# Convolution tap weights placed in another buffer and loaded before the attention; the four steps of an attention unit issued in the reverse order

### What is the reference?

```python
n = _rmsnorm(h, norm1_g)
q, k, v, u, g = _project(n, w_in, b_gate)        # one projection; u = ua * sigmoid(ub), g = sigmoid(...)
# attention: 16 heads in 4 groups, window 128, a sink value per head
m = maximum(max(s), sink); e = exp(s - m)
den = sum(e) + exp(sink - m)
ya = (e / den) @ v
# convolution branch: 31 taps per channel over 1,024 channels, LayerNorm, silu, pointwise
c = depthwise_conv(ubuf, conv_w) + conv_b
yc = silu(_layernorm(c)) @ w_conv_o
mix = (g0 * (ya @ w_attn_o) + g1 * yc) @ w_out
h = h + mix
y = _rmsnorm(h + square(relu(_rmsnorm(h, norm2_g) @ w_up)) @ w_down, norm_f_g)
```

### Which lines change?

The tap weights of the blocks 2 to 7 now go into `GATES` (behind the `ua` tiles), and their load is issued with those of the blocks 0 and 1, ahead of the attention; the reloads of the blocks 6 and 7 are gone. Two staging areas that lay there (the tails of u, k and v of the last group) move to `RS` and `TMP`. The store of `u` of the second half is made in two pieces of two blocks. In the attention, a step issues V of unit k-4, Tr of unit k-3, N of unit k-1 and S of unit k, where it was S, N, Tr, V; the sink column is written ahead of all four, under a name of its own.

```diff
-            ut = gtf[:, 3200:3200 + 768].rearrange("p (k c) -> p k c", c=96)
+            ut = RS[:, 0:768].rearrange("p (k c) -> p k c", c=96)
...
-            hs = slice(hf * 4, hf * 4 + 4)
-            dmas("sp", [(uscr[G.g, hs, :, 0:G.UW].rearrange("k p c -> p k c"), G.uT[:, hs, :])],
-                 reads=[f"uT{c}" for c in range(hf * 4, hf * 4 + 4)], writes=[f"us{hf}"], sem=f"d_us{hf}")
+                if m == 3 or m == 1 and hf:
+                    h0, hs = (ch - 1, slice(ch - 1, ch + 1)) if hf else (0, slice(0, 4))
+                    dmas("sp", [(uscr[G.g, hs, :, 0:G.UW].rearrange("k p c -> p k c"), G.uT[:, hs, :])],
+                         reads=[f"uT{c}" for c in range(h0, ch + 1)], writes=[f"us{c}" for c in range(h0, ch + 1)], sem=f"d_us{ch}")
...
-                place("GATES", [("tail", 12800, 19456)])
+                place("TMP", [("tail", 4160, 7744)])
...
             load_wd(0, "wd0")
             load_wd(1, "wd1")
+            place("GATES", [("wdm", 12800, 25088)])
+            wm = gtb[:, 6400:12544].rearrange("p (k a b) -> p k a b", k=6, a=32)
+            dmas("sp", [(wm, wdb[2:8].rearrange("k p a b -> p k a b"))], reads=["wdb"], writes=["wdm"], sem="d_wdm")
             yield
...
-            place("AT", [("wdm", 0, 8192)])
-            wm = AT[:, 0:4096].rearrange("p (k a b) -> p k a b", k=4, a=32)
-            dmas("sp", [(wm, wdb[2:6].rearrange("k p a b -> p k a b"))], reads=["wdb"], writes=["wdm"], sem="d_wdm")
...
-                wk, wv = (f"wd{ch % 2}", wd[ch % 2][:, :, :]) if ch < 2 or ch > 5 else ("wdm", wm[:, ch - 2, :, :])
+                wk, wv = (f"wd{ch}", wd[ch][:, :, :]) if ch < 2 else ("wdm", wm[:, ch - 2, :, :])
...
-                if ch < 2:
-                    load_wd(ch + 6, wk)
...
+                def pre(self):
+                    s2 = self.s2
+                    do("pool", "tensor_copy", ["cst"], [f"sk{s2}"], out=Sp[s2][:, :, 128], in_=nsk[:, self.kv * 4:self.kv * 4 + 4])
+
                 def S(self):
...
-                    do("pool", "tensor_copy", ["cst"], [f"sp{s2}"], out=Sp[s2][:, :, 128], in_=nsk[:, self.kv * 4:self.kv * 4 + 4])
...
                 if k < n:
-                    units[k].S()
+                    units[k].pre()
+                if 0 <= k - 4 < n:
+                    units[k - 4].V()
+                if 0 <= k - 3 < n:
+                    units[k - 3].Tr()
                 if 0 <= k - 1 < n:
                     units[k - 1].N()
-                if 0 <= k - 3 < n:
-                    units[k - 3].Tr()
-                if 0 <= k - 4 < n:
-                    units[k - 4].V()
+                if k < n:
+                    units[k].S()
                 yield
```

More of the change, by code:

```diff
@@ L492, in ub_stage @@
                         glu(G.ub[:, ch, 31:35, :].rearrange("p r b -> p (r b)"), t0, G.T, f"ub{ch}")
-                        glu(ut[:, ch, :], G.T - 96, G.T, "tail")
+                        glu(ut[:, ch, :], G.T - 96, G.T, f"RS{ch // 4}")
                     yield
-            hs = slice(hf * 4, hf * 4 + 4)
-            dmas("sp", [(uscr[G.g, hs, :, 0:G.UW].rearrange("k p c -> p k c"), G.uT[:, hs, :])],
-                 reads=[f"uT{c}" for c in range(hf * 4, hf * 4 + 4)], writes=[f"us{hf}"], sem=f"d_us{hf}")
-            if G.SA:
-                dmas("sp", [(sscr[hs].rearrange("k p c -> p k c"), G.ub[:, hs, :, :].rearrange("p k r b -> p k (r b)"))],
-                     reads=["ubs"] + [f"ub{c}" for c in range(hf * 4, hf * 4 + 4)], writes=[f"ss{hf}"], sem=f"d_ss{hf}")
+                if m == 3 or m == 1 and hf:
+                    h0, hs = (ch - 1, slice(ch - 1, ch + 1)) if hf else (0, slice(0, 4))
+                    dmas("sp", [(uscr[G.g, hs, :, 0:G.UW].rearrange("k p c -> p k c"), G.uT[:, hs, :])],
+                         reads=[f"uT{c}" for c in range(h0, ch + 1)], writes=[f"us{c}" for c in range(h0, ch + 1)], sem=f"d_us{ch}")
+                    if G.SA:
+                        dmas("sp", [(sscr[hs].rearrange("k p c -> p k c"), G.ub[:, hs, :, :].rearrange("p k r b -> p k (r b)"))],
+                             reads=["ubs"] + [f"ub{c}" for c in range(h0, ch + 1)], writes=[f"ss{c}" for c in range(h0, ch + 1)],
+                             sem=f"d_ss{ch}")
             if hf == 1:
                 if G.SA:
-                    dmas("sp", [(u_o[:, :, :], ut)], reads=["tail"], sem="d_o2")
+                    dmas("sp", [(u_o[:, :, :], ut)], reads=["RS0", "RS1"], sem="d_o2")
                 if not G.last:
@@ L511, in kv_stage @@
             place("R2", [("kT", ko, ko + 2 * ks_)] + [(f"v{i}", vo + i * vs_, vo + (i + 1) * vs_) for i in range(nv)])
-            kst = gtf[:, 3968:3968 + 384].rearrange("p (a c) -> p a c", c=192)
-            vst = gtf[:, 4352:4608]
-            vst2 = gtf[:, 4608:4864]
+            kst = tf[:, 1040:1424].rearrange("p (a c) -> p a c", c=192)
+            vst = tf[:, 1424:1680]
+            vst2 = tf[:, 1680:1936]
             s = load_slab()
             if G.SA:
-                place("GATES", [("tail", 12800, 19456)])
+                place("TMP", [("tail", 4160, 7744)])
                 place("MIX", [("KcT", 0, 8192), ("vcb", 8192, 16384), ("vs8", 16384, 20480), ("qc", 20480, 21504)])
@@ L598, in load_x @@
                         pairs.append((XS[i][32 * tap:32 * tap + 32, :, :], src))
-                dmas("sp", pairs, reads=[f"us{ch // 4}"] + ([f"ss{ch // 4}"] if G.SA else []), writes=[f"X{i}"], sem=f"d_X{i}")
+                dmas("sp", pairs, reads=[f"us{ch}"] + ([f"ss{ch}"] if G.SA else []), writes=[f"X{i}"], sem=f"d_X{i}")
             for ch in range(nb):
@@ L689, in att_stage @@
                   + [(f"PT{i}", 4160 + i * 2048, 4160 + (i + 1) * 2048) for i in range(2)])
-            place("TMP", [(f"sp{i}", i * 2064, (i + 1) * 2064) for i in range(2)])
+            place("TMP", [(f"{k}{i}", i * 2064, (i + 1) * 2064) for i in range(2) for k in ("sp", "sk")])
             Sp = [tf[:, i * 516:(i + 1) * 516].rearrange("p (g c) -> p g c", c=129) for i in range(2)]
@@ L747, in S @@
                         do("dve", "tensor_tensor", ["msk", f"sp{s2}"], [f"sp{s2}"], out=sp, in0=sp, in1=mad, op=ALU.add)
-                    do("dve", "tensor_reduce", [f"sp{s2}"], [f"nm{s3}"], out=sm[:, 0, s3, :], in_=Sp[s2], axis=AX.X, op=ALU.min)
+                    do("dve", "tensor_reduce", [f"sp{s2}", f"sk{s2}"], [f"nm{s3}"], out=sm[:, 0, s3, :], in_=Sp[s2], axis=AX.X, op=ALU.min)
                     for g in range(4):
-                        do("act", "activation", [f"sp{s2}", f"nm{s3}"], [f"P{s3}_{g}", f"dn{s3}"], out=Pb[s3][:, g, 0:129],
+                        do("act", "activation", [f"sp{s2}", f"sk{s2}", f"nm{s3}"], [f"P{s3}_{g}", f"dn{s3}"], out=Pb[s3][:, g, 0:129],
                            in_=Sp[s2][:, g, :], func=AF.Exp, scale=-1.0, bias=sm[:, 0, s3, g:g + 1],
@@ L788, in __init__, with pre @@
                     self.s2, self.s3 = k % 2, k % 4
+                def pre(self):
+                    s2 = self.s2
+                    do("dve", "tensor_copy", ["cst"], [f"sk{s2}"], out=Sps[s2][:, 264:265], in_=nsk[:, 16:17])
                 def S(self):
@@ L804, in S @@
                            in1=smk[hs, :], op=ALU.add)
-                    do("dve", "tensor_copy", ["cst"], [f"sp{s2}"], out=Sps[s2][:, 264:265], in_=nsk[:, 16:17])
-                    do("dve", "tensor_reduce", [f"sp{s2}"], [f"nm{s3}"], out=sm[:, 0, s3, 0:1], in_=Sps[s2], axis=AX.X, op=ALU.min)
-                    do("act", "activation", [f"sp{s2}", f"nm{s3}"], [f"P{s3}_{g}" for g in range(4)] + [f"dn{s3}"],
+                    do("dve", "tensor_reduce", [f"sp{s2}", f"sk{s2}"], [f"nm{s3}"], out=sm[:, 0, s3, 0:1], in_=Sps[s2], axis=AX.X, op=ALU.min)
+                    do("act", "activation", [f"sp{s2}", f"sk{s2}", f"nm{s3}"], [f"P{s3}_{g}" for g in range(4)] + [f"dn{s3}"],
                        out=Pb[s3][:, :, :].rearrange("p a b -> p (a b)")[:, 0:265], in_=Sps[s2], func=AF.Exp, scale=-1.0,
```

### What did one profiled run look like?

The page is one execution under the profiler, slowest core; times in us unless marked ns, Lnnn a source line. Parts: engine busy times, 40 slices in busy tenths (PEclk is TensorE's granted clock), DMA queues, the critical chain, the costliest instruction groups (busy, mean ns, idle before and its releaser), DMA issues.

```text
span 3545.8 us, 62090 instructions; the slowest of 8 cores (3528.3 to 3545.8 us)
## 1 busy us (share of the span) xinstructions
PE 3406.3 (96%) x24208; PEld 2202.0 (62%) x24208; DVE 1052.7 (30%) x1963; ACT 825.6 (23%) x1877; POOL 478.2 (13%) x604
## 2 busy tenths in 40 slices
PE   7979999999999989999999999998889999999997
PEld 5546777777776545666666666664556666666664
DVE  2423222222234434132222222345341222222223
ACT  2443132111101444113210111113431132110103
POOL 0112020011012113003001110121130030000003
PEclk9989999999999999999999999999989999999998
DMA  8775786677778375567666666687776575565553
GB/s 173 121 145 104 138 164 125 127 144 149 141 160 188 79 144 104 111 111 146 115 114 129 131 123 112 135 163 126 139 143 130 113 157 120 121 128 105 110 118 91
DMA packets 83262, 460.61 MB, mean 130 GB/s; under 512 B 7552, under 2 KB 39936, under 8 KB 61568
## 3 DMA queue, kind: packets, MB, share of 16 engines
q0 software_dynamic: 27520, 351.48, 55.8%
q1 hardware_dynamic: 55456, 105.17, 10.7%
HBM read 784.43 MB, written 31.49 MB: 230 GB/s over the span
## 4 chain that ended last, share of the span: by engine, by line
PE 87%; DMA 4%; DVE 3%; ACT 3%; issue 2%; POOL 1%; SPq 0%; ACTq 0%; DVEq 0%; POOLq 0%
PE ps L130 87%; DMA AT<-wdb 2%; ACT AT L130 1%; DVE R L130 1%; DMA yT<-R 1%; DVE TMP L130 1%; DMA MIX<-xm 1%; POOL R L130 1%; ACT TMP L130 1%; ACT R L130 0%; DVE sm L130 0%; SPq L130 0%; DVE AT L130 0%; ACT ring L130 0%; ACT GT L130 0%
## 5 line engine op out<-in xcount | busy, mean ns | idle before, releaser
L130 PE MATMUL ps<-N,w 128*128 128x384 bf16 (+3 forms) x11712 | 1798.3, 315 | 0.0
L130 PEld LDWEIGHTS ps<-N,w 128*128 128x128 bf16 x11712 | 1144.4, 98 | 644.4 <-issue 39.1
L130 PE MATMUL ps<-MIX,w 128*128 128x320 bf16 (+2 forms) x4608 | 688.8, 313 | 0.0
L130 PEld LDWEIGHTS ps<-MIX,w 128*128 128x128 bf16 x4608 | 450.9, 98 | 236.5
L130 PE MATMUL ps<-GT,w 128*128 128x320 bf16 (+2 forms) x3072 | 459.4, 313 | 0.0
L130 DVE SCALAR_TENSOR_TENSOR ring<-ps,TMP 128x320 f32<-128x320 f32 (+2 forms) x384 | 200.7, 524 | 678.6 <-PE ps L130 675.4
L130 DVE TENSOR_TENSOR R<-ps,R 128x320 f32<-128x320 f32 (+2 forms) x384 | 201.4, 524 | 672.0 <-PE ps L130 672.0
L130 PEld LDWEIGHTS ps<-GT,w 128*128 128x128 bf16 x3072 | 300.6, 98 | 157.9 <-issue 0.2
L130 POOL TENSOR_TENSOR TMP<-TMP 128x320 f32<-128x320 f32 (+2 forms) x222 | 209.3, 946 | 434.7 <-ACT TMP L130 434.7
L130 PE MATMUL ps<-R,w 128*128 128x320 bf16 (+2 forms) x1536 | 232.0, 312 | 3.2 <-ACT R L130 3.2
L130 DVE SCALAR_TENSOR_TENSOR GT<-GT,ps 128x320 f32<-128x320 f32 (+2 forms) x192 | 99.5, 520 | 398.6 <-PE ps L130 387.4
(11 more groups left out here) (104 smaller groups left out, 1409.0 us busy)
## 6 DMA issues: line engine op xcount, KB each, us to landing
w<-w_up POOLq DMA_DIRECT2D x48, 2048.0 KB, 16.9
w<-w_dn POOLq DMA_DIRECT2D x48, 2048.0 KB, 16.3
w<-w_in POOLq DMA_DIRECT2D x45, 2048.0 KB, 15.8
w<-w_ac POOLq DMA_DIRECT2D x12, 2048.0 KB, 17.1
w<-w_out POOLq DMA_DIRECT2D x12, 2048.0 KB, 16.2
AT<-xm SPq DMA_DIRECT2D x32, 384.0 KB, 11.6
AT<-xm SPq DMA_DIRECT2D x32, 352.0 KB, 9.3
MIX<-uscr SPq DMA_DIRECT2D x52, 167.0 KB, 6.3
```

Of the source, the lines that this page charges most:

```text
L130: ins = getattr(engobj, fn[0])(*fn[1], **fn[2])
```

### How fast was the old version?

| what | value |
|---|---|
| time, median of 3 runs | 3547.96 us |
| profiled execution, its own time | 3547.48 us |
| its span, slowest core (all cores) | 3545.8 us (3528.3 to 3545.8) |
| PE busy | 3406.3 us, 96% |
| DVE, ACT, POOL busy | 1052.7, 825.6, 478.2 us |
| chain that ended last | PE 87%, DMA 4%, DVE 3%, ACT 3%, issue 2%, POOL 1% |
| of the chain, DMA AT<-wdb | 2% |
| loads MIX<-uscr, issue to landing | 52, median 6.3 us |

### What was expected?

PE was taken to bound the kernel nearly everywhere, except at the convolution starts and in the attention. Gains of 35 + 3 + 8 less 4 us made 42 us, giving 3506 us, between 3486 and 3526.

### What happened to the run time?

About level: a run takes 0.45% less time than it did.

The changed kernel takes 3533.48 us (median of 6 runs) against 3549.04 us of the kernel before in the same comparison. The ratio is 0.9955, with a 95% interval of 0.994 to 0.997: about 16 us faster, where 42 were forecast and 3486 us was the low end and 3526 us the high end of the range. Runs in which the cores of a die showed a lower granted clock are left out of every ratio, so medians of all runs can lie above what a ratio says, and where the profiled run is such a one only the four cores of its other die are read.

A forecast was written before the change was run, and what follows sets the result against it.

The forecast's parts named there:

- waits for tap weights: Start of the convolution in each of three groups: loads issued ahead of the attention end these PE waits, minus 35 us.
- higher clock: Start of the convolution: matmuls behind the ended waits run at a higher granted clock, about 3 us more gained.
- late copies of u: Convolution, later blocks: shifted copies, no longer covered by the stall, may come late on nearly full DMA engines; plus 4 us.
- The term of the attention: Attention: waits for transposed probabilities and their sample part mostly go, but a loop limits this; 8 of 21 us counted.
- that keeps its order: Attention: loop of ACT's exponentials and next copy, DVE's predicated copy and minimum, said to hold units 4.45 us apart.
- The rows of waits: Attention: PE's waits for transposed probabilities, 15.3 us, and their sample part, 5.7 us, should mostly go.
- The rival of the forecast: Convolution copies 13 us late per group, attention loop 0.3 us longer in 76 units; about 3572 us; chance 0.03 slower.

### Why was the prediction wrong?

The forecast was 3506 us, from 35 us of waits for tap weights, 3 us of higher clock and 8 us of shorter waits in the attention, less 4 us for late copies of u. The kernel took 3533.48 us (ratio 0.9955). The direction was right; the gain was 16 us.

**The main cause.** The change joins a gain and a loss. With the early weights alone, the attention left as it was, the ratio is 0.9922 (median 3513.88 us) and the stretches from the first gate activation to the first write of the mix, in which the convolution runs, are 30 us shorter; with the reordered attention alone it is 1.0043, with 16 us more attention. Both together lengthen the attention from 403.6 to 420.7 us and shorten those stretches from 264.0 to 234.8 us. Of the 17.1 us of attention the order has 14.0 and a name of its own for the sink column 4.3; the early weights take 1.2 off.

**The term of the attention had the wrong sign.** The forecast said that ACT's exponentials and copy and DVE's predicated copy and minimum form a loop "that keeps its order", and took 8 us off, where 17.1 us came on. This is the step that failed. The forecast had read this loop, 4.45 us a round, in tiles without the gated product of u (ACT's tanh and DVE's product behind it), where the new order costs next to nothing (4.59 us). In tiles with the gated product, DVE's turn comes only when ACT's tanh is done behind the exponentials; the mask product (DVE's masked copy of an older unit's transposed probabilities out of PSUM) and the reciprocal, which before ran under the exponentials, now come next and hold the predicated copy of the newest scores for 0.60 and 0.09 us, and in rounds in which DVE also copies out a value product for another 0.60. The round from one predicated copy to the next grew from 4.85 to 5.62 and 6.21 us, and the 24 rounds of this kind in the three groups from 128.5 to 145.4 us in all: they hold nearly the whole loss. With PE in its old order and only DVE and ACT in the new one, the attention took 419.4 us against 406.7 with the old order on all engines, 12.7 of the 14.0 us. That the order on these two engines is enough is shown. How those 12.7 us divide is shown only in part: with the mask product alone moved back behind the minimum and the exponentials, the 24 rounds took 133.8 in place of 144.8 us (130.0 with the old order), so its place held 11.0 of their 14.8 us; but the other rounds, the sample units and the ends of the attention grew, so that the attention shortened by just 2.6 us and the time not measurably. PE then waited 38.4 us for the mask product; that this is why the rest grew is likely, not shown. What the places of the reciprocal and of the copy of the value product cost was not measured alone.

**The rows of waits were read as a gain.** PE's waits for transposed probabilities, 15.3 and 5.7 us, were counted as time that could come off. They did go from the list, but for 0.9 us, and 36.2 us under another name came in. PE waits in the attention because the loop of ACT and DVE is longer than its own work (busy for 114 of 140 us of the last group's attention, before and after); which instruction it waits at depends on the order. With the old order and early weights these waits were there (17.2 and 3.9 us), and the kernel was 14 us faster.

**The sink column.** Written ahead under its own name, it seemed to take an operation of GpSimd off the scores. It took nothing off the loop, but the minimum and the exponentials now have one more engine to wait for. Between otherwise equal kernels with the old order the attention took 406.7 us with the name and 402.4 without; the ratios, 0.9919 and 0.9922 with an interval up to 0.006 wide, don't tell the two apart.

**The convolution was right.** Over the cores the waits for tap weights averaged 32.4 us before (28.7 to 38.3), and none is left. The granted clock at the start of the first group's convolution (230 to 250 us) was 0.72 to 0.78 before, by core, and 1.00 on every core after, as forecast. What that gave apart from the waits was not measured. The Trainium skill, "TensorE: Matmul & The Clock Gate", section "Part 1: The HAM clock gate", says that TensorE has two clocks, 1.2 GHz after it has stood idle and 2.4 GHz when busy; the trace agrees in that the mean granted clock was 0.77 in the stretch where PE was busy for 8 of 20 us and 1.00 where it was busy throughout. The late copies of u cost 7.5 us on the slowest core (4.8 and 2.7) and 3.4 to 7.5 over the cores, 5.2 on average, where 4 were put down; they stand where the DMA share is 1.10 and 1.03, as the forecast said. The net was 29 us in place of 34.

**The rival of the forecast**, copies of u late by 13 us in each group and 0.3 us more in each of 76 units (the kernel has 64 prompt and 8 sample units, so 72), was half right. The copies cost 7.5 us in all. Its "scores, now last in a step, stretch the loop by 0.3 us" named the loss, but gave the wrong place for it: it is 0.7 us on average in each of 24 rounds. Scores late on PE are not what costs, since with PE's old order the loss is nearly the same; it is what stands ahead of the scores' copies on DVE and ACT. The Trainium skill, "Trainium Architecture — The Big Picture", section "Inside one NeuronCore", says that each engine has its own instruction stream and that engines meet only through semaphores. The runs show what follows: one order of the program is an order for each engine, and these have prices of their own. The new one on ACT and DVE alone cost 12.7 us of attention, on PE alone 34, on all together 14.0.

### What carries over to other kernels?

Before reordering a software pipeline, write down the loop between engines that sets its period, and for each engine what will stand between two of its members after the change; an operation that ran in the shadow of another engine is free only as long as it stays there. Don't count the waits of an engine that is not on that loop as a gain: here 20 us of them went and 36.2 came under another name. And look up every shared single buffer when the orders of two engines drift apart: PE's new order alone cost 34 us of attention, most of it in waits for one PSUM bank to be copied out.

### What was not expected of the hardware?

One more dependency on another engine, for an operation that already waits, had a price on the loop although what it waits for was mostly long done (GpSimd's write of the sink column ended 2.8 us before the minimum in the median). In otherwise equal kernels with the old order, the medians over all units from the predicated copy to the minimum and from there to the first exponential were 0.84 and 0.79 us with the sink column under the scores' name, 0.90 and 0.84 us under its own; over the three groups 4.3 us of attention. Issuing transfers was not free either where the DMA engines were nearly full: in the last group one issue of SP, for a transfer whose issue took 0.43 us in the median, took 4.96 us at the start of the convolution (DMA share 0.93), and three more 1.59 to 2.44. That the full engines are the reason is not shown:

```profile
2555.46 4.96 SPq L130 DMA_DIRECT2D R<-sscr  x1
2560.47 1.85 SPq L130 DMA_DIRECT2D R<-uscr  x1
2562.36 2.44 SPq L130 DMA_DIRECT2D R<-sscr  x1
2564.85 1.59 SPq L130 DMA_DIRECT2D R<-uscr  x1
```
